# Choosing experts among 80 rank pairs instead of 256, with six row products moved into the stage of the choice

## The chip, the core and the metric

The kernel runs on one core of a Trainium2 chip. The core has five engines with an instruction queue each: TensorE (PE) for matrix products, VectorE (DVE) and ScalarE (ACT) for elementwise work, GpSimd (POOL) and SyncE (SP), which here mostly issue transfers. Sixteen DMA engines move data between HBM and the on-chip memory. The queues meet only at semaphores. The metric is the device time of one execution in microseconds (us); the median of three runs of the kernel before is 1907.45 us (1903.71, 1907.45, 1908.88).

## The reference

The kernel computes one decoder layer for 256 tokens of width 2048: an attention mixer, a cross-attention, and the part that matters here, a product-key retrieval over 128 x 128 = 16384 experts of one neuron each ("PEER"). Each of 8 heads scores 128 row keys and 128 column keys, keeps the 16 best of each, adds them in pairs, and keeps the 16 best of the 256 sums:

```python
s = jnp.einsum('thcd,hckd->thck', q, sub_keys)        # t tokens, h heads, c = row or column key
sv, si = lax.top_k(s, 16)
cand = (sv[:, :, 0, :, None] + sv[:, :, 1, None, :]).reshape(tb, PEER_HEADS, K * K)
cidx = (si[:, :, 0, :, None] * 128 + si[:, :, 1, None, :]).reshape(tb, PEER_HEADS, K * K)
top_v, top_j = lax.top_k(cand, 16)
eidx = jnp.take_along_axis(cidx, top_j, axis=-1)
gw = softmax(top_v)
a = gelu(einsum('td,thkd->thk', x, exp_u[eidx]))
out = einsum('thk,thkd->td', gw * a, exp_v[eidx])
```

Both lists are sorted downwards. A pair of ranks (i, j), counted from 0, has at least (i+1)(j+1)-1 pairs that are no smaller, so it can be among the 16 best only if (i+1)(j+1) is at most 16.

## The kernel before

**How the work is split.** For 192 of the 256 tokens the experts are computed densely: every expert is multiplied with every token on TensorE, and a gate matrix, zero except for the chosen experts, weighs the results. The other 64 tokens (the last of the upper half) are computed by rows: their 64 x 128 chosen experts are 64 columns of 128 (token, choice) pairs. For each column GpSimd issues an indirect transfer that gathers 128 rows of 2048 numbers (1 MB) from `peer_u`, VectorE multiplies them with the tokens' rows and sums (line 1705); then the same for `peer_v` (line 1711). These 128 "row products" are numbered 0 to 127. `gathers(upto)` issues on VectorE all row products up to a number, and it is called from many places of VectorE's program, which is what spreads them over the rest of the kernel. Three buffers (`BUFS = 3`) hold rows: the load of row n waits until product n-3 has been done (`row_used`), and product n waits for its load (`row_landed`). Loads 0 to 2 are issued as soon as the choice of the upper half is known.

**The stages from 640 us on.** TensorE first makes the key scores. Then it works through 40 early slots (`early_slot`, line 833), blocks of 128 experts for which one 1 MB tile each comes on SyncE's queue (eight buffers), 16 matmuls a slot. Beside the first 23 of them VectorE makes the choice, the upper half of the tokens first, then the lower (`for t in (1, 0)`): `best16` finds the 16 best of the key scores for 16 lists, the pair sums are made in `cand` (line 1730), `best16` finds the 16 best of 8 lists of 256 sums, and the index is taken apart in row and column rank and looked up. Then come `gathers(IN_EXP)`, that is row products 0 to 2, the sum and the division of the softmax, and `pick_ready`. TensorE, having done slots 0 to 22, waits for `pick_ready`, turns the choice (line 843), does slot 23, and then makes the gate matrix in 48 steps (line 853) from one-hot matrices that VectorE writes (lines 1787, 1790), a quarter of a slot behind each. After this stage the dense output products of the early experts run (lines 863 to 867, "V0"), and then 11 late groups of 8 blocks of experts, hidden and output products in turn (lines 931, 933, 863 to 867), for which ScalarE and VectorE split each tile into a high and a low part. All order is written by hand.

**The table of row products** says how many are done by which place:

| constant | place in VectorE's program | row products done by then |
|---|---|---|
| `IN_EXP = 3` | ahead of the softmax's sums | 3 |
| `IN_CHOICE = 4` | ahead of the one-hot stage | 4 |
| `IN_G = 15` | end of the one-hot stage | 15 |
| `IN_LOADING = 2` | between it and V0 | 17 |
| `IN_V0 = 20` | in V0 | 37 |
| `IN_LATE = 9` | in each late group, 3 in its first part (`IN_LATE_U`) | 46, 55, ... 127, then the last |

Of the kernel before, what the change touches and what calls it, by code (L numbers as in the profile page):

```python
# [14 lines left out]
F32 = mybir.dt.float32  # L15
F32R = mybir.dt.float32r
U32 = mybir.dt.uint32
ALU = mybir.AluOpType
# [3 lines left out]
P = 128  # L22
# [51 lines left out]
ND = 192  # L74
NS = T - ND
PAIRS = PEER_H * TOPK
GATHERS = PAIRS * NS // P
BUFS = 3

# [28 lines left out]


GELU_G = 7  # L110
GELU_I = 7
H2_AT = 31
V_FIRST = 5
IN_EXP, IN_CHOICE = 3, 4
IN_G, IN_LOADING, IN_V0, IN_LATE = 15, 2, 20, 9
IN_LATE_U = 3


# [14 lines left out]
def build(nc, a):  # L133
    with ExitStack() as ctx:
# [103 lines left out]
        with ExitStack() as c3:  # L238
            sv = sb("sv", [P, 16, TOPK], c=c3)
            si = sb("si", [P, 16, TOPK], U32, c3)  # L240
            sif = sb("sif", [P, 16, TOPK], F32, c3)
            tv = sb("tv", [P, TT, PEER_H, TOPK], c=c3)
            tj = sb("tj", [P, PEER_H, TOPK], U32, c3)
            tji = sb("tji", [P, 2, PEER_H, TOPK], U32, c3)
            tjf = sb("tjf", [P, 2, PEER_H, TOPK], F32, c3)
            pick = sb("pick", [P, TT, 3, PEER_H, TOPK], c=c3)
            eixf = sb("eixf", [P, PAIRS], c=c3)
            eix = sb("eix", [P, PAIRS], U32, c3)
            gsum = sb("gsum", [P, TT, PEER_H], c=c3)
            subk = sb("subk", [P, 16, P], c=c3)  # L250
            sc = sb("sc", [P, 16, P], c=c3)
# [51 lines left out]
            slot = split_b[:] if m % RH == 0 else split_a[:, m % RH - 1]  # L303
            return slot[:, 0, :], slot[:, 1, :]

        cand = pq[:, 0:8, :].rearrange("p h (i j) -> p h i j", i=TOPK)
        hot = pq[:, 8:16, :].rearrange("p h (i j) -> p h i j", i=TOPK)

        landed = [sem(f"landed{r}") for r in range(R)]
# [158 lines left out]
        def _(pool):  # L468
# [59 lines left out]
            for n in range(2 * GATHERS):  # L528
                if n >= BUFS:
                    pool.wait_ge(row_used, n - BUFS + 1)  # L530
                if n == 2 * BUFS:
                    pool.wait_ge(pick_ready, TT)
                    for half in range(2):
                        pool.dma_start(gpair[half * NS:(half + 1) * NS, :],
                                       pick[NS:P, 1, 2].rearrange("p h k -> p (h k)")[:, half * GATHERS:(half + 1) * GATHERS]
                                       ).then_inc(gpair_landed, 16)
                table, k = (a["peer_u"], n) if n < GATHERS else (a["peer_v"], n - GATHERS)
                pool.indirect_dma_start(rows[:, n % BUFS, :], None, table,  # L538
                                        bass.IndirectOffsetOnAxis(ap=eidx[:, k:k + 1], axis=0)).then_inc(row_landed[n % BUFS], 16)
# [776 lines left out]
        def _(dve):  # L1316
# [406 lines left out]
            for t in (1, 0):  # L1723
# [3 lines left out]
                       lambda b, i: sv[:, b, 8 * i:8 * i + 8], lambda b, i: si[:, b, 8 * i:8 * i + 8])  # L1727
                st.done(dve.tensor_copy(sif[:], si[:]))
                halves = sv[:].rearrange("p (h c) k -> p h c k", c=2)
                st.done(dve.tensor_tensor(cand, halves[:, :, 0, :].unsqueeze(3).broadcast_to(SQUARES),  # L1730
                                          halves[:, :, 1, :].unsqueeze(2).broadcast_to(SQUARES), ALU.add))
                st.settle()
                pairs = lambda h: cand[:, h].rearrange("p i j -> p (i j)")
                best16(PEER_H, pairs,
                       lambda h, i: tv[:, t, h, 8 * i:8 * i + 8], lambda h, i: tj[:, h, 8 * i:8 * i + 8])

                st.done(dve.tensor_copy(gsum[:, t], tv[:, t, :, 0]))
                st.done(dve.tensor_scalar(tji[:, 0], tj[:], 4, None, ALU.logical_shift_right))
                st.done(dve.tensor_scalar(tji[:, 1], tj[:], TOPK - 1, None, ALU.bitwise_and))
                st.settle()  # L1740
                st.done(dve.tensor_copy(tjf[:], tji[:]))
                spread = lambda ap: ap.unsqueeze(2).broadcast_to([P, PEER_H, TOPK])
                dve.tensor_tensor(tv[:, t], tv[:, t], spread(gsum[:, t]), ALU.subtract).then_inc(tv_ready, 1)
                st.settle()
# [256 lines left out]
```

## Time and profile before

| | |
|---|---|
| median of three runs | 1907.45 us |
| span of the profiled execution, first to last instruction | 1905.7 us |
| TensorE busy | 98% |
| VectorE busy | 77% |
| ScalarE busy | 44% |
| GpSimd busy | 18% |
| mean granted TensorE clock | 0.992 of full speed |
| bytes moved | 548.22 MB |

The profiled execution is given by its span alone; the time of a run that belongs to it stands nowhere. The span is 1.75 us below the median of the runs, which takes in the little that lies around it. "Busy" for TensorE counts matmuls whose ends are modelled, so it says that matmuls stood close together; whether the engine waited is read from the starts and from the view of the waits. The VectorE share is an average over stages: some two thirds of the span in the first stages, near nine tenths from 700 us on.

### The profile page before, as it was taken

To read this page: it belongs to the slowest core of one execution; us is meant where nothing else is said; L and a number is where in the kernel's file an instruction comes from. 1 tells how busy PE (TensorE), PEld (TensorE's weight loads), DVE (VectorE), ACT (ScalarE), POOL (GpSimd) and SP (SyncE) were. 2 spreads that over 40 slices of the span, in tenths; PEclk is the share of its full clock that TensorE was granted. 3 is DMA by queue.
4 is the path that set the end of the run, shared out by engine and by line. 5 is a ranking of instruction groups with operands and counts; after the bars stand their busy time and mean duration, and the time that the engine had idled before them with its cause. 6 is when DMAs were issued, how large, how long until landed. Compare 5 with 4: busy or idle time off the path is not lost.

```text
span 1905.7 us, 25814 instructions
## 1 busy us (share of the span) xinstructions
PE 1866.7 (98%) x10388; PEld 1638.1 (86%) x10388; DVE 1459.0 (77%) x1920; ACT 841.7 (44%) x1138; POOL 343.3 (18%) x216
## 2 busy tenths in 40 slices
PE   7999999999989999999999999999999999999997
PEld 6888888888778999999777889889899898898895
DVE  5444555567674599896888888988988989989886
ACT  4333455444443101223455455455455454454552
POOL 1000122000000001101333223322222323223200
PEclk9999999999989999999999999999999999999999
DMA  8445433755343766889999989999989999989881
GB/s 312 190 168 197 169 118 131 287 193 226 133 155 116 269 251 254 343 338 334 339 361 372 374 342 366 390 352 377 382 349 383 373 350 392 361 359 387 351 318 45
DMA packets 100199, 548.22 MB, mean 288 GB/s; under 512 B 8704, under 2 KB 33344, under 8 KB 35952
## 3 DMA queue, kind: packets, MB, share of 16 engines
q1 hardware_dynamic: 53424, 374.37, 51.5%
q0 software_dynamic: 20096, 147.04, 19.0%
q10 hardware_dynamic: 26560, 25.17, 4.3%
q8 instruction: 82, 1.34, 0.3%
q14 instruction: 37, 0.30, 0.0%
HBM read 530.74 MB, written 14.68 MB: 286 GB/s over the span
## 4 chain that ended last, share of the span: by engine, by line
PE 96%; DVE 1%; ACT 1%; DMA 1%; issue 1%; SPq 0%; POOL 0%; DVEq 0%; ACTq 0%
PE bank L931 14%; PE bank L833 11%; PE bank L569 11%; PE bank L586 9%; PE bank L933 7%; PE bank L864 6%; PE bank L863 6%; PE bank L867 6%; PE bank L865 6%; PE bank L866 6%; PE bank L571 5%; PE bank L853 2%; PE bank L799 1%; DMA ring_raw<-in_stream 1%; PE bank L611 1%
## 5 line engine op out<-in xcount | busy, mean ns | idle before, releaser
L569 PE MATMUL bank<-act_split,ring_hi 128*128 128x512 f32 x896 | 326.1, 406 | 13.9 <-DVE ring_lo L1337 8.0
L1326 DVE TENSOR_TENSOR ring_lo<-ring_raw,ring_hi 128x2048 fp32r<-128x2048 f32 (+1 forms) x94 | 206.5, 2200 | 142.8 <-ACT ring_hi L995 142.6
L1798 DVE TENSOR_TENSOR split_a<-experts,split_a 128x2048 fp32r<-128x2048 f32 x120 | 274.8, 2290 | 52.7 <-ACT split_a L1251 52.3
L1251 ACT CAST split_a<-experts 128x2048 fp32r<-128x2048 f32 x120 | 229.7, 1914 | 139.1 <-PE bank L867 138.4
L931 PE MATMUL bank<-h_split,split_a 128*128 128x384 f32 x944 | 270.8, 359 | 0.0
L571 PE MATMUL bank<-act_split,ring_lo 128*128 128x256 f32 x896 | 252.6, 282 | 0.0
L933 PE MATMUL bank<-h_split,split_a 128*128 128x192 f32 x944 | 236.3, 250 | 0.0
L538 POOL DMA_INDIRECT rows<-in_peer_u,eidx x64 | 139.7, 2183 | 448.3 <-DVE rows L1705 442.6
L538 POOL DMA_INDIRECT rows<-in_peer_v,eidx x64 | 151.1, 2361 | 370.3 <-DVE hrow L1711 346.6
L995 ACT CAST ring_hi<-ring_raw 128x2048 fp32r<-128x2048 f32 (+1 forms) x94 | 172.6, 1837 | 102.1 <-PE bank L586 66.0
L569 PEld LDWEIGHTS bank<-act_split,ring_hi 128*128 128x128 f32 x896 | 170.4, 190 | 54.0 <-DVE act_split L1337 8.0
L833 PE MATMUL bank<-h2T,experts 128*128 128x192 f32 x1280 | 216.3, 326 | 0.0
L833 PEld LDWEIGHTS bank<-h2T,experts 128*128 128x128 f32 x1280 | 206.9, 190 | 0.0
L933 PEld LDWEIGHTS bank<-h_split,split_a 128*128 128x128 f32 x944 | 180.3, 191 | 0.3
L931 PEld LDWEIGHTS bank<-h_split,split_a 128*128 128x128 f32 x944 | 177.1, 188 | 0.7
L571 PEld LDWEIGHTS bank<-act_split,ring_lo 128*128 128x128 f32 x896 | 171.2, 191 | 0.1
L1798 DVE TENSOR_TENSOR split_b<-experts,split_b 128x2048 fp32r<-128x2048 f32 x61 | 139.7, 2289 | 39.9 <-ACT split_b L1251 39.7
L586 PE MATMUL bank<-ring_hi,act_split 128*128 128x512 f32 x512 | 161.3, 394 | 0.0
L1251 ACT CAST split_b<-experts 128x2048 fp32r<-128x2048 f32 x61 | 116.7, 1913 | 82.3 <-PE bank L867 78.0
L1705 DVE SCALAR_TENSOR_TENSOR rows<-rows,hrow 128x2048 f32<-128x2048 f32 x64 | 146.1, 2286 | 3.6 <-DMA rows<-in_peer_u,eidx 3.5
L1711 DVE SCALAR_TENSOR_TENSOR hrow<-rows,wpair,hrow 128x2048 f32<-128x2048 f32 x63 | 147.8, 2347 | 0.0
L931 PE MATMUL bank<-h_split,split_b 128*128 128x384 f32 x464 | 134.1, 359 | 0.0
(273 smaller groups left out, 3449.3 us busy)
## 6 DMA issues: line engine op xcount, KB each, us to landing
experts<-in_stream SPq DMA_DIRECT2D x221, 1024.0 KB, 6.7
ring_raw<-in_stream SPq DMA_DIRECT2D x95, 1024.0 KB, 4.8
late_raw<-in_stream SPq DMA_DIRECT2D x35, 1024.0 KB
gate_matrix<-stage ACTq DMA_DIRECT2D x12, 1024.0 KB
gbuf<-gate_matrix ACTq DMA_DIRECT2D x16, 768.0 KB, 13.2
gb<-in_ln_g POOLq DMA_DIRECT2D x3, 1024.0 KB, 5.1
gb<-in_ln_b POOLq DMA_DIRECT2D x3, 1024.0 KB, 9.3
act_raw<-in_xT SPq DMA_DIRECT2D x4, 512.0 KB, 8.0
```

The lines of the kernel that those rows point to most:

```text
L538: pool.indirect_dma_start(rows[:, n % BUFS, :], None, table, bass.IndirectOffsetOnAxis(ap=eidx[:, k:k + 1], axis=0)).then_inc(row_landed[n ...
L569: pe.matmul(bank[n % 2][:, :], hi[:, k * P:(k + 1) * P], act_split[:, k].rearrange("p c t -> p (c t)"), start=(k == 0), stop=False, skip_g ...
L571: last = pe.matmul(bank[n % 2][:, 0:T], lo[:, k * P:(k + 1) * P], actT_hi[:, k, :], start=False, stop=(k == KO - 1), skip_group_check=True)
L586: last = pe.matmul(outs[t][:, :], act[x][:, k, t * P:(t + 1) * P], ring[w][:, r, j * 512:(j + 1) * 512], start=(q == 0 and j == 0 and n == 0),
L833: last = pe.matmul(bank[(N_U + k) % 2][:, 0:ND], experts[:, k % RP, ko * P:(ko + 1) * P], h2T[:, ko, :], start=(ko == 0), stop=(ko == KO - 1))
L931: pe.matmul(b[:, 0:2 * ND], hi[:, w], h2_split[:, ko].rearrange("p c t -> p (c t)"), start=(ko == 0), stop=False, skip_group_check=True)
L933: last = pe.matmul(b[:, 0:ND], lo[:, w], h2_split[:, ko, 0, :], start=False, stop=(ko == KO - 1), skip_group_check=True)
L995: act.copy(ring_hi[:, r, 0:n], ring_raw[:, r, 0:n]).then_inc(hi_ready, 1)
L1251: act.copy(split(m)[0], tile).then_inc(split_hi, 1)
L1326: dve.tensor_tensor(ring_lo[:, r, 0:n], ring_raw[:, r, 0:n], ring_hi[:, r, 0:n].bitcast(F32), ALU.subtract).then_inc(lo_ready, 1)
L1711: ins = dve.scalar_tensor_tensor(out=hrow[:], in0=rows[:, b, :], scalar=wpair[:, k:k + 1], in1=hrow[:], op0=ALU.mult, op1=ALU.add)
L1798: dve.tensor_tensor(lo, raw_slot(split_slot(m))[0], hi.bitcast(F32), ALU.subtract).then_inc(split_lo, 1)
```

## The change

The 256 sums of a head become 80. With `RUN = 8` the candidates are kept as 10 runs of 8: row rank 0 with all 16 column ranks (2 runs), row ranks 1 to 7 with column ranks 0 to 7 (7 runs), and row ranks 8 to 15 with column rank 0 (1 run). `best16` then works on 80 numbers a head, in 5 passes of 8 instructions as before. The position in the 80 has to be turned back into the two ranks, by six more small instructions. And the table of row products changes, so that nine of them (0 to 8) stand ahead of the softmax's sums instead of three; the one-hot stage has 12 instead of 11, V0 21 instead of 20, and a late group 8 instead of 9, with the last three in the last group. `GELU_I` moves the one activation over the summed row products to the place in group 7 behind the 64th product.

```diff
-GELU_I = 7
+GELU_I = 1
-IN_EXP, IN_CHOICE = 3, 4
-IN_G, IN_LOADING, IN_V0, IN_LATE = 15, 2, 20, 9
+IN_EXP, IN_CHOICE = 9, 10
+IN_G, IN_LOADING, IN_V0, IN_LATE = 22, 2, 21, 8
...
-        cand = pq[:, 0:8, :].rearrange("p h (i j) -> p h i j", i=TOPK)
+        cand = pq[:, 0:8, 0:CANDS].rearrange("p h (r c) -> p h r c", c=RUN)
...
-                if n == 2 * BUFS:
+                if n == 4 * BUFS:
                     pool.wait_ge(pick_ready, TT)
...
-                st.done(dve.tensor_tensor(cand, halves[:, :, 0, :].unsqueeze(3).broadcast_to(SQUARES),
-                                          halves[:, :, 1, :].unsqueeze(2).broadcast_to(SQUARES), ALU.add))
+                fronts, backs = halves[:, :, 0, :], halves[:, :, 1, :]
+                top, most = TOPK // RUN, [P, PEER_H, RUN - 1, RUN]
+                st.done(dve.tensor_tensor(cand[:, :, 0:top, :].rearrange("p h r c -> p h (r c)"), backs,
+                                          fronts[:, :, 0:1].broadcast_to([P, PEER_H, TOPK]), ALU.add))
+                st.done(dve.tensor_tensor(cand[:, :, top:RUNS - 1, :], fronts[:, :, 1:RUN].unsqueeze(3).broadcast_to(most),
+                                          backs[:, :, 0:RUN].unsqueeze(2).broadcast_to(most), ALU.add))
+                st.done(dve.tensor_tensor(cand[:, :, RUNS - 1, :], fronts[:, :, RUN:TOPK],
+                                          backs[:, :, 0:1].broadcast_to([P, PEER_H, RUN]), ALU.add))
...
-                st.done(dve.tensor_scalar(tji[:, 0], tj[:], 4, None, ALU.logical_shift_right))
-                st.done(dve.tensor_scalar(tji[:, 1], tj[:], TOPK - 1, None, ALU.bitwise_and))
+                st.done(dve.tensor_scalar(tji[:, 0], tj[:], 3, None, ALU.logical_shift_right))
+                st.done(dve.tensor_scalar(tji[:, 1], tj[:], RUN - 1, None, ALU.bitwise_and))
                 st.settle()
-                st.done(dve.tensor_copy(tjf[:], tji[:]))
+                st.done(dve.tensor_copy(tjs[:], tji[:]))
+                st.settle()
+                run, col, rank = tjs[:, 0], tjs[:, 1], tjf
+                st.done(dve.scalar_tensor_tensor(out=rank[:, 0], in0=run, scalar=float(RUNS - 1), in1=col, op0=ALU.is_ge,
+                                                 op1=ALU.mult))
+                st.done(dve.tensor_scalar(rank[:, 1], run, 1.0, float(RUN), ALU.is_equal, ALU.mult))
+                st.settle()
+                st.done(dve.tensor_tensor(col, col, rank[:, 0], ALU.subtract))
+                st.done(dve.tensor_scalar(run, run, 1.0, 0.0, ALU.subtract, ALU.max))
+                st.settle()
+                st.done(dve.tensor_tensor(rank[:, 0], rank[:, 0], run, ALU.add))
+                st.done(dve.tensor_tensor(rank[:, 1], rank[:, 1], col, ALU.add))
```

VectorE's order at the pair sums and the first of the five passes over them, in the kernel before (`pq` is the tile that holds `cand`, `sv` the key scores, `tv` and `tj` the best values and their places):

```order
L1730 TENSOR_TENSOR pq<-sv 128x2048
L1679 MAX tv<-pq 128x8 [waits dve_step]
L1679 MAX tv<-pq 128x8 x7
L1682 MAX_INDEX tj<-tv,pq 128x8 [waits dve_step]
L1682 MAX_INDEX tj<-tv,pq 128x8 x7
L1684 MATCH_REPLACE pq<-tv,pq 128x256 x8
```

and after the change:

```order
L1736 TENSOR_TENSOR pq<-sv 128x8x16
L1738 TENSOR_TENSOR pq<-sv 128x8x56
L1740 TENSOR_TENSOR pq<-sv 128x8x8
L1683 MAX tv<-pq 128x8 [waits dve_step]
L1683 MAX tv<-pq 128x8 x7
L1686 MAX_INDEX tj<-tv,pq 128x8 [waits dve_step]
L1686 MAX_INDEX tj<-tv,pq 128x8 x7
L1688 MATCH_REPLACE pq<-tv,pq 128x80 x8
```

One sum over 2048 numbers a partition became three over 128, 448 and 64; the passes have the same number of instructions, over 80 numbers instead of 256.

VectorE's order from the end of the choice on, in the kernel before (the row products are the rows with `rows,apair`; `TENSOR_TENSOR pick` raises `pick_ready`, for which TensorE waits):

```order
L1754 TENSOR_REDUCE pick<-pq 128x128 [waits dve_step]
L1705 SCALAR_TENSOR_TENSOR rows,apair<-rows,hrow 128x2048 [waits row_landed0,hrow_landed,dve_step]
L1705 SCALAR_TENSOR_TENSOR rows,apair<-rows,hrow 128x2048 [waits row_landed1]
L1705 SCALAR_TENSOR_TENSOR rows,apair<-rows,hrow 128x2048 [waits row_landed2]
L1767 TENSOR_REDUCE gsum<-pick 128x8 [waits te_done]
L1767 TENSOR_REDUCE gsum<-pick 128x8
L1769 RECIPROCAL gsum<-gsum 128x16 [waits dve_step]
L1772 TENSOR_TENSOR pick<-pick,gsum 128x128 [waits dve_step]
L1772 TENSOR_TENSOR pick<-pick,gsum 128x128
L1775 MEMSET fold 128x64
L1777 TENSOR_TENSOR fold<-ident 128x64 x2
L1705 SCALAR_TENSOR_TENSOR rows,apair<-rows,hrow 128x2048 [waits row_landed0]
```

and after the change, from the second row product on (the first stands just ahead, as before):

```order
L1709 SCALAR_TENSOR_TENSOR rows,apair<-rows,hrow 128x2048 [waits row_landed1]
L1709 SCALAR_TENSOR_TENSOR rows,apair<-rows,hrow 128x2048 [waits row_landed2]
L1709 SCALAR_TENSOR_TENSOR rows,apair<-rows,hrow 128x2048 [waits row_landed0]
L1709 SCALAR_TENSOR_TENSOR rows,apair<-rows,hrow 128x2048 [waits row_landed1]
L1709 SCALAR_TENSOR_TENSOR rows,apair<-rows,hrow 128x2048 [waits row_landed2]
L1709 SCALAR_TENSOR_TENSOR rows,apair<-rows,hrow 128x2048 [waits row_landed0]
L1709 SCALAR_TENSOR_TENSOR rows,apair<-rows,hrow 128x2048 [waits row_landed1]
L1709 SCALAR_TENSOR_TENSOR rows,apair<-rows,hrow 128x2048 [waits row_landed2]
L1788 TENSOR_REDUCE gsum<-pick 128x8 [waits te_done]
L1788 TENSOR_REDUCE gsum<-pick 128x8
L1790 RECIPROCAL gsum<-gsum 128x16 [waits dve_step]
L1793 TENSOR_TENSOR pick<-pick,gsum 128x128 [waits dve_step]
```

Eight row products stand here between the first one and the softmax's sums, where there were two, and the fourth to the ninth of them need loads into the three buffers that wait for the first to the sixth. On GpSimd the order of the loads is the same; only the small copy of the weights (`gpair`) moves from ahead of load 6 to ahead of load 12.

## Rows read from the trace of the kernel before

**Rows 1.** The page, busy time of each engine over the span.
```profile
PE 1866.7 (98%) x10388; PEld 1638.1 (86%) x10388; DVE 1459.0 (77%) x1920; ACT 841.7 (44%) x1138; POOL 343.3 (18%) x216
```

**Rows 2.** Waits of TensorE, 600 to 960 us: who for whom, total, times, longest.
```profile
PE bank L820 <- DVE pq L1332: 0.9, 1, 0.9
```

**Rows 3.** Windows: length, then busy us of each engine, granted clock, DMA share, GB/s.
```profile
800.00:820.00 20.00, 19.94 (x143) 19.23 (x142) 19.58 (x52) 5.90 (x11) 1.88 (x2) 1.00 0.92 354
1500.00:1600.00 100.00, 100.00 (x551) 86.78 (x550) 91.02 (x67) 49.19 (x55) 33.81 (x14) 1.00 0.95 378
```

**Rows 4.** Timeline of VectorE: start us, us, line, operation, tiles, count; choice of the upper half.
```profile
643.55 3.27 DVE L1679 MAX8 sv<-bank 128x8 f32<-128x128 f32 x16 [7.50 <-PE bank L820]
...
663.18 0.29 DVE L1728 CAST sif<-si 128x256 f32<-128x256 uint32 x1
663.39 2.28 DVE L1730 TENSOR_TENSOR pq<-sv 128x2048 f32<-128x2048 f32 x1
665.71 2.71 DVE L1679 MAX8 tv<-pq 128x8 f32<-128x256 f32 x8
...
680.93 0.17 DVE L1737 COPY gsum<-tv 128x8 f32<-128x8 f32 x1
...
681.61 0.28 DVE L1743 TENSOR_TENSOR tv<-tv,gsum 128x128 f32<-128x128 f32 x1
```

**Rows 5.** Timeline of VectorE after the choice; in brackets idle time and its releaser.
```profile
748.30 2.29 DVE L1705 SCALAR_TENSOR_TENSOR rows<-rows,hrow 128x2048 f32<-128x2048 f32 x1
...
754.95 0.48 DVE L1767 TENSOR_REDUCE gsum<-pick 128x8 f32<-128x128 f32 x2
...
755.74 0.49 DVE L1772 TENSOR_TENSOR pick<-pick,gsum 128x128 f32<-128x128 f32 x2
...
760.07 2.29 DVE L1705 SCALAR_TENSOR_TENSOR rows<-rows,hrow 128x2048 f32<-128x2048 f32 x1 [3.54 <-DMA rows<-in_peer_u,eidx]
...
764.38 1.11 DVE L1787 TENSOR_SCALAR oh<-iota_row,idxT 128x128 f32<-128x128 f32 x4 [2.01 <-ACT idxT L1220]
```

**Rows 6.** Timeline of GpSimd, 750 to 757 us: issues of the row loads.
```profile
750.87 2.75 POOL L538 DMA_INDIRECT rows<-in_peer_u,eidx  x1 [45.79 <-DVE rows L1705]
753.92 1.91 POOL L538 DMA_INDIRECT rows<-in_peer_u,eidx  x1 [0.30 <-issue]
756.14 0.94 POOL L538 DMA_INDIRECT rows<-in_peer_u,eidx  x1 [0.31 <-issue]
```

**Rows 7.** Row loads issued in 640:765, 756:756.5, 764:765, 828:829, one row each.
```profile
DMA to landing us min/median/max: 7.5/9.5/14.4
...
DMA to landing us min/median/max: 12.0/12.0/12.0
...
DMA to landing us min/median/max: 8.8/8.8/8.8
...
DMA to landing us min/median/max: 5.5/5.5/5.5
```

**Rows 8.** Timeline of TensorE around the turning of the choice.
```profile
762.96 0.82 PE L843 MATMUL bank<-ident,pick 128*128 128x128 f32 x6
763.61 5.37 PE L833 MATMUL bank<-h2T,experts 128*128 128x192 f32 x32
```

**Rows 9.** Windows, as in rows 3: the DMA engines before and while rows are loaded.
```profile
740.00:750.00 10.00, 10.00 (x64) 10.00 (x63) 9.86 (x5) 0.66 (x2) 0.00 (x0) 1.00 0.56 195
755.00:760.00 5.00, 5.00 (x32) 5.00 (x32) 1.46 (x10) 1.54 (x2) 1.77 (x2) 1.00 1.02 433
```

**Rows 10.** Two earlier waits of TensorE, and windows behind them.
```profile
80.16 0.50 PE L569 MATMUL bank<-act_split,ring_hi 128*128 128x512 f32 x1 [3.54 <-DVE qkT L1332]
...
82.00:85.00 3.00, 3.00 (x11) 2.54 (x10) 2.84 (x3) 0.43 (x1) 0.00 (x0) 0.50 1.03 429
...
537.10 1.11 PE L808 MATMUL bank<-ident,hres 128*128 128x128 f32 x4 [5.03 <-DVE hres L1627]
...
536.00:546.00 10.00, 6.80 (x25) 5.22 (x26) 8.78 (x14) 3.74 (x9) 0.00 (x0) 0.50 0.00 1
```

More of the change, by code:

```diff
@@ L76 @@
 PAIRS = PEER_H * TOPK
+RUN = 8
+RUNS = TOPK // RUN + RUN
+CANDS = RUNS * RUN
 GATHERS = PAIRS * NS // P
@@ L245, in build @@
             tjf = sb("tjf", [P, 2, PEER_H, TOPK], F32, c3)
+            tjs = sb("tjs", [P, 2, PEER_H, TOPK], F32, c3)
             pick = sb("pick", [P, TT, 3, PEER_H, TOPK], c=c3)
@@ L1729, in _ @@
                 halves = sv[:].rearrange("p (h c) k -> p h c k", c=2)
-                st.done(dve.tensor_tensor(cand, halves[:, :, 0, :].unsqueeze(3).broadcast_to(SQUARES),
-                                          halves[:, :, 1, :].unsqueeze(2).broadcast_to(SQUARES), ALU.add))
+                fronts, backs = halves[:, :, 0, :], halves[:, :, 1, :]
[6 more added lines that the diff above has]
+                                          backs[:, :, 0:1].broadcast_to([P, PEER_H, RUN]), ALU.add))
                 st.settle()
-                pairs = lambda h: cand[:, h].rearrange("p i j -> p (i j)")
+                pairs = lambda h: cand[:, h].rearrange("p r c -> p (r c)")
                 best16(PEER_H, pairs,
```

## The prediction

> **What bounds the kernel now.** I read the page's busy times first, then the waits of TensorE, then the timelines of VectorE, GpSimd and TensorE around the choice, and last single loads and the DMA windows. TensorE is busy for 98% of the span and VectorE for 77% [rows 1]. The reader is to see next that TensorE does not wait for VectorE where the change works: between 600 and 960 us it has a single wait of 0.9 us, at the key scores [rows 2], and in windows of the one-hot stage and of a late group it is busy for 19.94 of 20 us and for 100.00 of 100 us, while VectorE has 0.4 and 9 us to spare [rows 3]. So from the key scores to the end TensorE sets the time. VectorE's work there is cover: less of it brings nothing, and only what makes TensorE wait costs something. The change touches one place where TensorE waits for a result of VectorE, the choice (`pick_ready`), and the question is how late that comes.
>
> **The room at that place.** TensorE has done its 23 early slots and turns the choice at 762.96 us [rows 8]. VectorE starts the sums of the softmax at 754.95 and the last product that raises `pick_ready` for the lower half at 755.74, and is through with that one (half of 0.49 us) at about 756.05 [rows 5], so 1.1 us after it began the sums. The room is 762.96 - 756.05 = 6.9 us.
>
> **What the shorter choice saves.** The five passes of `best16` over 8 lists of 256 run from 665.71 to 680.93 us, 15.22 us; over 16 lists of 128 they run from 643.55 to 663.18, 19.63 us, or 9.82 for 8 lists [rows 4]. That is 5.40 us for 128 numbers, 0.0422 us a number; at 80 numbers it makes 9.82 - 48 x 0.0422 = 7.79 us, and saves 7.43. The bounds are 5.40 saved, if nothing gets shorter below 128, and 15.22 x 176/256 = 10.46, if time went with width alone; I take the line through the two measured widths. The pair sums take 2.32 us for 2048 numbers (663.39 to 665.71) [rows 4]; 640 numbers are 0.72 us of it, and with some 0.15 us for each of two more instructions 1.0, which saves 1.3. The six new small instructions are at most as long as the 128 x 128 one of 0.28 us [rows 4], 1.7 us together. Net 7.43 + 1.3 - 1.7 = 7.0 us for a half, 14.1 for both, with bounds of 10.0 and 20.1. The first row product, at 748.30 us before [rows 5], then starts at S = 734.2 (728.2 to 738.3).
>
> **What six more row products cost there.** Alone they are 6 x 2.22 us = 13.3 (the first three run from 748.30 to 754.95, that is to S + 6.65 [rows 5]), which would just fill what was saved. But rows 3 to 8 aren't there yet. Row 3 may be loaded only when product 0 is done. In the trace its load is issued at 750.87, 0.36 us after product 0, and product 3 starts at 760.07, having waited 3.54 us [rows 5, 6]: S + 11.8. Row 5 is issued at 756.14 [rows 6] and takes 12.0 us to land [rows 7], since it stands behind two others: 768.1, S + 19.8. In the kernel before this cost nothing, as products 4 and 5 came only in the one-hot stage. Now product 5 runs from S + 19.8 to S + 22.0, the load of row 8 is issued at S + 22.4, and product 8 waits for it. For that load I take 8.8 us, as the load of row 6 took, issued at 764.1 under the same conditions (one row ahead of it, tiles of the early slots beside it) [rows 7]. Row 8 lands at S + 31.2, its product ends at S + 33.4, and `pick_ready` comes 1.1 us later, at S + 34.5 = 768.7 us. TensorE turned the choice at 762.96: it waits 5.7 us. The bounds of this one unknown are the shortest and the longest load of rows in the trace, 5.5 and 14.4 us [rows 7]: a wait of 2.4 or 11.3 us. A second way to the same number is bandwidth. Ahead of the loads the DMA engines move 195 GB/s, with rows beside it 433 [rows 9]; the rows get 238 GB/s, 4.4 us for one of 1.05 MB, so row 8 lands 5 x 4.4 = 22 us behind row 3, at S + 33.8, and the wait is 8.3 us. I take 6, near the first way, which goes by single loads and not by a mean.
>
> The Trainium skill ("DMA: Bandwidth & Descriptors", the section on the anatomy of a SWDGE transfer) fits such a transfer at 2.0 us plus its bytes over 436 GB/s, an estimate of 4.4 us from issue to landing for a row tile, and with it there would be no wait at all. The seven loads issued before 765 us took 7.5 to 14.4 us, median 9.5 [rows 7], so the trace disagrees in this stretch; the case has its own chance below.
>
> **Behind the choice.** Product 9 stands ahead of the one-hot stage. Its row is issued when product 6 is done and takes no longer than row 8 did; TensorE needs 0.65 us for the turning and 5.2 for slot 23 before it wants the first one-hot (in the trace 763.61 with 5.37 us [rows 8]), VectorE began them at 764.38 [rows 5] that is 4.4 us ahead of the end of slot 23 for 1.7 us of work. Product 9 fits beside slot 23, cost 0; if its row takes as long as 14.4 us the cover is gone and up to 4 us are added. The twelfth product of the one-hot stage is one in four steps where there was almost one in four; VectorE has 0.4 of 20 us left there [rows 3], so I count 0, at most its 2.2 us. V0 and the late groups keep or lose VectorE work beside a full TensorE: 0. The last three products in the last group are as many as other groups have in the same part: 0.
>
> **The clock.** Behind a wait of 3.54 us the granted clock was 0.50 in the window of 82 to 85 us, behind one of 5.03 us it was 0.50 from 536 to 546 us [rows 10], the lower of the two levels (1.2 instead of 2.4 GHz). At half speed half of such a stretch is lost: 1.5 us in the first case, up to 5 in the second, less what falls into the wait itself. I take 2 us, nearer to the first, since the slots behind the wait are dense and the rest of the second stretch held more waits.
>
> **The sum.** 6 + 2 = 8 us on a profiled span of 1905.7. That span lies 1.75 us under the median; I put the sum on the median: 1907.45 + 8 = 1915.5 us. Nothing comes back later, as TensorE has no idle time behind it to give up.
>
> **The rivals.**
> - *The rows come in time (not slower).* If row loads take what the shortest took, 5.5 us [rows 7], row 5 lands at S + 13.3, product 5 ends at S + 15.5, row 8 lands at S + 21.4 and `pick_ready` comes at S + 24.7 = 758.9, 4 us ahead of need. Time as before, 1907.5. It speaks for it that the 5.5 us were measured only 60 us later, beside the same tiles; against it that no load of this stretch was that quick. A saving at its upper bound (S = 728.2) with loads of 8.8 us ends nearly here too: 762.7. The case decides where the loads of rows 3 to 8 come in under about 7.5 us each.
> - *The long wait.* The loads queue as rows 0 to 2 did (14.4 us for the last), or the passes over 80 numbers are no shorter than over 128 (S = 738.3): wait of 10 to 11 us, and a half-speed stretch of 10 us behind it, of which 4 are lost. Time 1907.45 + 11 + 4 = 1922.5.
> - *VectorE is a hidden bound of V0 and the late groups (faster).* 91 products stood behind V0 and 83 do now: 8 x 2.29 us [rows 5] = 18 us, if each is on the path, less the 8 of the choice: 1907.45 - 10 = 1897. Against it stand 100.00 of 100 us busy and no wait of TensorE [rows 2, 3]; for it only VectorE's 91%.
> - *The change doesn't shorten the choice at all* would be a wait above that of the long one; the instructions are over 80 numbers in the built order, so I count it with that case.
>
> **Chances.** Forecast 0.55, its own range 1911 to 1919. Rows in time 0.30. Long wait 0.10. VectorE hidden bound 0.05. A difference of 0.3% (5.7 us) is about what three runs with a spread of 5.2 us can tell from none. Slower by more than that: 0.47 of the forecast's 0.55 and the long wait, 0.57. Within 0.3%: the rows in time and the rest of the forecast, 0.38. Faster: 0.05. The range that holds 8 in 10 goes from 1906 (rows in time, and the scatter of the median below) to 1924 (the long wait).
>
> **What would show it.** In the profile after: the first row product near 734 us; on VectorE, two or three waits for the loads of rows among products 3 to 8, 10 to 15 us together; a row in the waits of TensorE, for VectorE's `pick` ahead of the turning of the choice, 4 to 8 us long, where there was none; a granted clock of 0.5 for a few us behind it; and TensorE's first one-hot product near 776 instead of 768.81. From there to the end the same distance as before. The forecast is wrong if the turning of the choice stands at 762.96 again, or if the distance from it to the end differs from before by more than 2 us beyond the half-speed stretch.

## The result, and the profile after

The changed kernel took 1919.01 us (median of five runs, 1916.01 to 1923.98), the kernel before beside it 1908.02 us (1903.71 to 1909.07). The ratio is 1.0069, with a 95% interval of 1.0053 to 1.0084: 11 us slower by the medians, and 13 us (10 to 16) by the ratio. Of all executions reported here and below one was slow, one of the ten of nine_to_seven, with 2296.59 us at a mean granted clock of 0.751, and its ratio leaves it out. The profiled execution of the changed kernel took 1919.47 us, its span is 1917.7 us, 12.0 us more than the span of before. The mean granted clock is 0.989.

The page after the change, busy us and share of the span of each engine, the line that answers to [rows 1]:

```profile
PE 1869.4 (97%) x10388; PEld 1641.3 (86%) x10388; DVE 1445.1 (75%) x1936; ACT 841.5 (44%) x1138; POOL 331.6 (17%) x216
```

VectorE has 14 us less to do and TensorE 3 us more, and the kernel is slower. The waits of TensorE from 600 to 960 us, as in [rows 2] (total us, times, longest):

```profile
PE bank L847 <- DVE pick L1793: 9.2, 1, 9.2
PE bank L824 <- DVE pq L1336: 0.9, 1, 0.9
```

The first line is new. TensorE stands for 9.2 us at the turning of the choice and waits for VectorE's `pick`. What VectorE waited for is in the view of all waits from 640 to 905 us:

```profile
DVE rows L1709 <- DMA rows<-in_peer_u,eidx: 17.8, 7, 4.6
```

Seven times, for 17.8 us in all, it waited for the load of a row; before it was once, for 3.54 us. Its timeline, with the idle time ahead of an instruction in brackets, to be set beside [rows 5]:

```profile
732.02 2.29 DVE L1709 SCALAR_TENSOR_TENSOR rows<-rows,hrow 128x2048 f32<-128x2048 f32 x1
...
743.36 2.29 DVE L1709 SCALAR_TENSOR_TENSOR rows<-rows,hrow 128x2048 f32<-128x2048 f32 x1 [4.61 <-DMA rows<-in_peer_u,eidx]
...
747.08 2.29 DVE L1709 SCALAR_TENSOR_TENSOR rows<-rows,hrow 128x2048 f32<-128x2048 f32 x1 [1.42 <-DMA rows<-in_peer_u,eidx]
...
752.51 2.29 DVE L1709 SCALAR_TENSOR_TENSOR rows<-rows,hrow 128x2048 f32<-128x2048 f32 x1 [3.14 <-DMA rows<-in_peer_u,eidx]
...
757.49 2.29 DVE L1709 SCALAR_TENSOR_TENSOR rows<-rows,hrow 128x2048 f32<-128x2048 f32 x1 [2.67 <-DMA rows<-in_peer_u,eidx]
...
762.46 2.29 DVE L1709 SCALAR_TENSOR_TENSOR rows<-rows,hrow 128x2048 f32<-128x2048 f32 x1 [2.67 <-DMA rows<-in_peer_u,eidx]
...
767.44 2.29 DVE L1709 SCALAR_TENSOR_TENSOR rows<-rows,hrow 128x2048 f32<-128x2048 f32 x1 [2.67 <-DMA rows<-in_peer_u,eidx]
...
770.45 0.49 DVE L1793 TENSOR_TENSOR pick<-pick,gsum 128x128 f32<-128x128 f32 x2
...
771.80 2.29 DVE L1709 SCALAR_TENSOR_TENSOR rows<-rows,hrow 128x2048 f32<-128x2048 f32 x1 [0.58 <-DMA rows<-in_peer_u,eidx]
```

Product 0 starts at 732.02, 1 and 2 follow, and then each of products 3 to 8 waits for its row. From product 5 on they start 4.97 us apart, though each takes 2.2 us. The loads on GpSimd (start us, duration us, and in brackets idle time and its releaser), as [rows 6]:

```profile
745.93 0.94 POOL L542 DMA_INDIRECT rows<-in_peer_u,eidx  x1 [5.13 <-DVE rows L1709]
749.65 0.94 POOL L542 DMA_INDIRECT rows<-in_peer_u,eidx  x1 [2.79 <-DVE rows L1709]
755.08 0.94 POOL L542 DMA_INDIRECT rows<-in_peer_u,eidx  x1 [4.50 <-DVE rows L1709]
760.06 0.94 POOL L542 DMA_INDIRECT rows<-in_peer_u,eidx  x1 [4.04 <-DVE rows L1709]
```

The load of row 8 is the one of 755.08. The landing times from issue, first for the loads issued from 734 to 766 us (shortest, median, longest) and then for row 8 alone, as [rows 7]:

```profile
DMA to landing us min/median/max: 8.7/11.6/12.8
...
DMA to landing us min/median/max: 12.3/12.3/12.3
```

Windows (length, busy us of TensorE, its weight loads, VectorE, ScalarE and GpSimd, granted clock, DMA share, GB/s), as [rows 9]:

```profile
745.00:750.00 5.00, 5.00 (x32) 5.00 (x32) 2.96 (x4) 0.33 (x1) 1.29 (x2) 1.00 1.02 428
755.00:760.00 5.00, 5.00 (x33) 5.00 (x32) 2.30 (x2) 0.33 (x1) 0.94 (x1) 1.00 1.00 419
765.00:770.00 5.00, 0.00 (x0) 0.00 (x0) 2.56 (x4) 0.00 (x0) 0.94 (x1) 0.50 1.01 419
770.00:775.00 5.00, 4.20 (x15) 4.21 (x16) 4.35 (x13) 0.96 (x2) 1.54 (x3) 0.50 0.97 395
```

The DMA engines are full, 419 to 428 GB/s, also from 765 to 770 us, when TensorE does nothing and frees no tile: the tiles of the early slots that still had been asked for kept coming. How the two streams shared them is in the view of the queues (packets, MB, share; `q0` carries the rows, `q1` the tiles), from 745 to 765 us and from 770 to 775:

```profile
q0 software_dynamic: 615, 4.43, 53.0%
q1 hardware_dynamic: 546, 4.04, 48.0%
...
q0 software_dynamic: 266, 1.96, 96.5%
q1 hardware_dynamic: 12, 0.01, 0.5%
```

They got about half each, 4.43 and 4.04 MB, and 1.05 MB each from 765 to 770 us too. Only from 770 us on were the tiles through and had the rows the engines to themselves. The granted clock is 0.50 in the last two of the windows above. The timeline of TensorE, as [rows 8]:

```profile
770.80 1.54 PE L847 MATMUL bank<-ident,pick 128*128 128x128 f32 x6 [9.22 <-DVE pick L1793]
772.13 6.87 PE L837 MATMUL bank<-h2T,experts 128*128 128x192 f32 x32
778.84 1.05 PE L857 MATMUL bank<-oh 128*128 128x128 f32 x8
```

The turning takes 1.33 us to its successor's start instead of 0.65, and slot 23 from 772.13 to 778.84, 6.71 us instead of the 5.20 from 763.61 to the first one-hot product at 768.81. So the lower clock level cost 2.2 us.

The sum of the two spans: the changed kernel had come to the key scores 1.5 us earlier, which nothing in the change explains (over the eleven profiles of this case that place lies anywhere from 637.78 to 645.00 us); the wait is +9.2, the clock +2.2; the first one-hot product is thus 10.0 us late (778.84 against 768.81), or 11.6 us late counted from the key scores. From there to the end it is 2.0 us longer (1138.9 against 1136.9), nearly all of it in V0; more on that below.

The choice itself got shorter as it was meant to. The five passes over the upper half's 8 lists, to be set beside [rows 4]:

```profile
662.82 1.25 DVE L1683 MAX8 tv<-pq 128x8 f32<-128x80 f32 x8
...
670.70 0.17 DVE L1747 COPY gsum<-tv 128x8 f32<-128x8 f32 x1
```

7.88 us instead of 15.22. From the first pass over key scores to product 0 it is 90.0 us (642.01 to 732.02) where it was 104.75 (643.55 to 748.30).

### The profile page after: what moved, and what is told of

It is laid out like the page before. It is cut to its first block, busy times and chain, and to the rows that moved or that the text cites. A ratio compares the mean times of both kernels' runs of the same rounds, so it can differ in the third digit from the quotient of the medians.

```text
span 1917.7 us, 25830 instructions
## 1 busy us (share of the span) xinstructions
PE 1869.4 (97%) x10388; PEld 1641.3 (86%) x10388; DVE 1445.1 (75%) x1936; ACT 841.5 (44%) x1138; POOL 331.6 (17%) x216
## 4 chain that ended last, share of the span: by engine, by line
PE 87%; DVE 7%; DMA 2%; ACT 1%; issue 1%; SPq 0%; POOL 0%; DVEq 0%; ACTq 0%
PE bank L935 14%; PE bank L573 10%; PE bank L590 9%; PE bank L937 7%; PE bank L868 6%; PE bank L871 6%; PE bank L869 6%; PE bank L867 6%; PE bank L870 6%; PE bank L575 5%; PE bank L837 5%; PE bank L857 2%; DMA rows<-in_peer_u,eidx 1%; PE bank L803 1%; DMA ring_raw<-in_stream 1%
## 5 line engine op out<-in xcount | busy, mean ns | idle before, releaser
L542 POOL DMA_INDIRECT rows<-in_peer_u,eidx x64 | 129.1, 2016 | 427.3 <-DVE rows L1709 423.8
L1709 DVE SCALAR_TENSOR_TENSOR rows<-rows,hrow 128x2048 f32<-128x2048 f32 x64 | 145.9, 2285 | 17.8 <-DMA rows<-in_peer_u,eidx 17.8
```

The costliest lines, as they stand in the source:

```text
L542: pool.indirect_dma_start(rows[:, n % BUFS, :], None, table, bass.IndirectOffsetOnAxis(ap=eidx[:, k:k + 1], axis=0)).then_inc(row_landed[n ...
```

## The experiments

All were compared with the kernel before on the same chip. The theory to be tested: TensorE waits for the choice, because six row products stand ahead of its last step whose rows aren't loaded yet, with three buffers and DMA engines that the tiles of the early slots share. The rivals: it is the work of six more products; it is the new choice; it is what was moved into V0; or the loads are slow by themselves.

| kernel | median us (runs) | before us | ratio, 95% interval | new wait of TensorE |
|---|---|---|---|---|
| changed kernel | 1919.01 (5) | 1908.02 | 1.0069, 1.0053 to 1.0084 | 9.2 |
| short_choice | 1904.38 (10) | 1905.51 | 0.9991, 0.9980 to 1.0002 | 0 |
| table_only | 1928.70 (4) | 1905.51 | 1.0108, 1.0088 to 1.0127 | 17.6 |
| nine_to_seven | 1908.11 (10) | 1905.51 | 1.0008, 0.9994 to 1.0021 | 0 |
| dummies | 1905.78 (10) | 1905.51 | 1.0001, 0.9990 to 1.0011 | 0 |
| thin_tiles | 1906.05 (10) | 1906.02 | 1.0002, 0.9991 to 1.0013 | 0 |
| nine_to_eight | 1914.57 (4) | 1906.02 | 1.0046, 1.0029 to 1.0063 | 4.6 |
| no_v_rows | 1906.87 (10) | 1906.02 | 1.0008, 0.9998 to 1.0017 | 0 |
| sums_first | 1917.87 (4) | 1906.02 | 1.0059, 1.0036 to 1.0082 | 9.6 |
| seven_rest_old | 1905.06 (12) | 1906.53 | 0.9998, 0.9986 to 1.0009 | 0 |

The profiles give a second measure that the scatter of the first 640 us doesn't touch: the distance from VectorE's first pass over the key scores (643.55 us in the kernel before) to TensorE's first one-hot product (768.81), and from there to the end.

| kernel | key scores to first one-hot, us | first one-hot to the end, us |
|---|---|---|
| before | 125.26 | 1136.9 |
| no_v_rows | 125.26 | 1137.9 |
| short_choice | 125.26 | 1137.8 |
| dummies | 125.25 | 1137.8 |
| seven_rest_old | 125.32 | 1136.8 |
| nine_to_seven | 125.26 | 1138.7 |
| thin_tiles | 125.26 | 1139.0 |
| nine_to_eight | 131.61 | 1139.3 |
| sums_first | 135.06 | 1141.0 |
| changed kernel | 136.83 | 1138.9 |
| table_only | 145.21 | 1138.2 |

Where TensorE has no new wait, the first distance is that of before within 0.1 us. The first five rows have 37 row products done by the end of V0, the others 45.

In the kernels of the experiments `GELU_I` goes with the table (7 with 37 products, 1 with 45), and in table_only so does the place of the copy of the weights.

**The two halves of the change apart: short_choice and table_only.** The first keeps the choice over 80 sums and takes the old table:

```diff
-IN_EXP, IN_CHOICE = 9, 10
-IN_G, IN_LOADING, IN_V0, IN_LATE = 22, 2, 21, 8
+IN_EXP, IN_CHOICE = 3, 4
+IN_G, IN_LOADING, IN_V0, IN_LATE = 15, 2, 20, 9
```

> The changed kernel with the old table of row products (3, 4, 15, 2, 20, 9), so the choice over 80 sums alone. Theory 1 (TensorE waits for the loads of rows 3 to 8): the first row product starts at 732 to 734 us as in the changed kernel, no row product waits ahead of the softmax's sums, TensorE doesn't wait for the choice, time as before within 0.2% (1906 to 1910): 15 us less work of VectorE are worth nothing. Theory 2 (TensorE waits because VectorE has six more products of work there, whatever the loads do): the same, as they are gone. Rival 3 (the dearer part of the change is the new choice itself): 5 us or more above before.

It can't be told from the kernel before. VectorE's timeline shows where its 15 us went, the third row product and then the softmax's sums:

```profile
733.00 2.29 DVE L1709 SCALAR_TENSOR_TENSOR rows<-rows,hrow 128x2048 f32<-128x2048 f32 x1
...
749.92 0.48 DVE L1788 TENSOR_REDUCE gsum<-pick 128x8 f32<-128x128 f32 x2 [14.63 <-ACT pick L1220]
```

They became 14.6 us of idle time, here ahead of ScalarE's exponentials, which are issued behind early slot 20. The new choice costs nothing and brings nothing. The other half is the kernel before with the new table:

```diff
-IN_EXP, IN_CHOICE = 3, 4
-IN_G, IN_LOADING, IN_V0, IN_LATE = 15, 2, 20, 9
+IN_EXP, IN_CHOICE = 9, 10
+IN_G, IN_LOADING, IN_V0, IN_LATE = 22, 2, 21, 8
```

> The kernel before with the new table of row products (9, 10, 22, 2, 21, 8), so the six products moved, behind the old, long choice. Theory 1: the choice comes as late behind the first row product (at 748.3) as in the changed kernel, 38.8 us, at 787; TensorE waits 22 to 24 us and loses 2 to 4 us at the lower clock level: 1933 to 1937. Theory 2: only the work counts, 748.3 + 9 x 2.22 + 1.1 = 769.4, a wait of 6.5 us and 2 of clock: 1916 to 1918.

The moved products are the loss: the wait of TensorE is

```profile
PE bank L843 <- DVE pick L1772: 17.6, 1, 17.6
```

and 1928.7 us is nearer to the 1933 to 1937 of theory 1 than to the 1916 to 1918 of theory 2, but under both bounds of the first, as the wait was 17.6 us and not 22 to 24. Its VectorE timeline says why:

```profile
769.52 2.29 DVE L1705 SCALAR_TENSOR_TENSOR rows<-rows,hrow 128x2048 f32<-128x2048 f32 x1 [2.36 <-DMA rows<-in_peer_u,eidx]
...
773.89 2.29 DVE L1705 SCALAR_TENSOR_TENSOR rows<-rows,hrow 128x2048 f32<-128x2048 f32 x1 [2.07 <-DMA rows<-in_peer_u,eidx]
...
776.36 2.29 DVE L1705 SCALAR_TENSOR_TENSOR rows<-rows,hrow 128x2048 f32<-128x2048 f32 x1 [0.17 <-DMA rows<-in_peer_u,eidx]
...
778.83 2.29 DVE L1705 SCALAR_TENSOR_TENSOR rows<-rows,hrow 128x2048 f32<-128x2048 f32 x1 [0.18 <-DMA rows<-in_peer_u,eidx]
```

Products 5 and 6 still waited 2.36 and 2.07 us, products 7 and 8 only 0.17 and 0.18. TensorE stood still long enough here for the tiles of its slots to run out, and then the rows had the DMA engines to themselves: from 775 to 780 us the queue of rows moved 1.29 MB and the queue of tiles nothing. So how long a load takes hangs on how long TensorE has been standing, which the expectation had left out.

**Work or loads: dummies.** The short choice with the old table, and ahead of the sums six instructions of a row product's size without a load:

```diff
             gathers(IN_EXP)
+            for n in range(6):
+                st.done(dve.scalar_tensor_tensor(out=pq[:, 8 * (n % 2):8 * (n % 2) + 8, :].rearrange("p h k -> p (h k)"),
+                                                 in0=hrow[:], scalar=1.0, in1=hrow[:], op0=ALU.mult, op1=ALU.mult,
+                                                 accum_out=eixf[:, n:n + 1]))
+                st.settle()
```

> The short choice with the old table of row products, and six instructions on VectorE ahead of the softmax's sums of the size of a row product (2048 numbers, multiply and sum) that take the tokens' rows twice and need no load; their result isn't used. Theory 1 (loads): VectorE is through with them and the sums at 732 + 9 x 2.25 + 1.1 = 753.5, TensorE doesn't wait, time as before within 0.2%. Theory 2 (the work itself, or VectorE's use of memory beside TensorE): TensorE waits 5 us or more, time 1914 and more.

The first and the last of the six, and the sums behind them:

```profile
735.68 2.28 DVE L1787 SCALAR_TENSOR_TENSOR pq<-hrow 128x2048 f32<-128x2048 f32 x1
...
747.34 2.29 DVE L1787 SCALAR_TENSOR_TENSOR pq<-hrow 128x2048 f32<-128x2048 f32 x1
...
750.48 0.48 DVE L1793 TENSOR_REDUCE gsum<-pick 128x8 f32<-128x128 f32 x2 [0.84 <-ACT pick L1220]
```

They were through by 749.6, filling just the time that the shorter choice had freed; TensorE didn't wait and the time is that of before (1.0001). The work of six products alone costs nothing. It is the wait for their rows.

**What makes the loads late: thin_tiles.** The changed kernel, in which the tiles of the early slots are loaded only in their first 128 of 2048 columns, from the ninth tile on. The rest of each tile is left out, so the results are wrong:

```diff
                 tile, landing, _ = raw_slot(n)
-                sp.dma_start(tile, a["stream"][S_U0 + n]).then_inc(landing, 16)
+                part = slice(0, P if n < N_EARLY else 2048)
+                sp.dma_start(tile[:, part], a["stream"][S_U0 + n][:, part]).then_inc(landing, 16)
```

> The changed kernel with the loads of the early slots' tiles 8 to 39 and of V0's tiles (all loads on SyncE's queue from the ninth expert tile to the last early one) cut to the first 128 of 2048 columns, so the tiles are wrong from there on; all instructions of the engines stay. It takes away what the row loads share the DMA engines with. Theory 1a (rows 3 to 8 are late because both streams together fill the DMA engines, 420 to 430 GB/s in the profile after): the loads land 6 to 8 us after their issue instead of 9 to 13, product 8 ends near 757, TensorE doesn't wait, time as before the change, 1904 to 1909. Theory 1b (the loads take that long by themselves, issue and round trip): they stay near 12 us, TensorE waits 9 us, 1916 to 1918.

The expectation names V0's tiles too, but the edit reaches only the 40 tiles of the early slots (`N_EARLY` is 40); those of V0 stayed whole, 1024 KB each in the trace.

Products 3 and 8, and the last step of the choice:

```profile
741.89 2.29 DVE L1710 SCALAR_TENSOR_TENSOR rows<-rows,hrow 128x2048 f32<-128x2048 f32 x1 [3.17 <-DMA rows<-in_peer_u,eidx]
...
756.58 2.29 DVE L1710 SCALAR_TENSOR_TENSOR rows<-rows,hrow 128x2048 f32<-128x2048 f32 x1 [0.30 <-DMA rows<-in_peer_u,eidx]
...
759.60 0.49 DVE L1794 TENSOR_TENSOR pick<-pick,gsum 128x128 f32<-128x128 f32 x2
```

and the landing times of the loads issued from 734 to 766 us:

```profile
DMA to landing us min/median/max: 5.6/6.4/7.6
```

6.4 us instead of 11.6, `pick_ready` some 1.4 us ahead of TensorE, no wait, and a ratio of 1.0002. The rows alone now kept the DMA engines full (share 1.00), and products 4 to 6 started 2.8 and 2.7 us apart instead of 4.97:

```profile
745.00:750.00 5.00, 5.00 (x32) 5.00 (x31) 4.25 (x4) 0.33 (x1) 1.33 (x2) 1.00 1.00 375
```

The lateness of the rows in the changed kernel is the sharing of full DMA engines. A part of it stays without the tiles: product 3 still waited 3.17 us, for a load that can't be issued before product 0 is done.

**One product less at a time: nine_to_eight and nine_to_seven.**

```diff
-IN_EXP, IN_CHOICE = 9, 10
-IN_G, IN_LOADING, IN_V0, IN_LATE = 22, 2, 21, 8
+IN_EXP, IN_CHOICE = 8, 9
+IN_G, IN_LOADING, IN_V0, IN_LATE = 21, 2, 22, 8
```

> The changed kernel with eight row products ahead of the softmax's sums and nine ahead of the one-hot stage, the one taken out in V0 (table 8, 9, 21, 2, 22, 8). Theory 1: rows come 5 us apart, so the choice comes 5 us earlier than with nine: a wait of 4 to 4.5 us, 1 to 2 us at the lower clock level, 1911 to 1913 against 1905.5 to 1908 before. Rival (the wait is a matter of a threshold, as of the clock alone, and not of each row): near 1906 or near 1917.

The wait of TensorE

```profile
PE bank L847 <- DVE pick L1793: 4.6, 1, 4.6
```

is half that with nine, and the window behind it has a clock between the levels:

```profile
765.00:770.00 5.00, 4.84 (x22) 4.85 (x23) 3.82 (x11) 0.96 (x2) 0.97 (x2) 0.66 1.01 418
```

The time, 8.5 us above before (ratio 1.0046), was above the 1911 to 1913 expected. The expectation had left out what follows the choice: in the profile 4.6 us of waiting and 1.8 of clock make the first one-hot product 6.35 us late, and 1.4 to 2.4 us come behind it. With seven and eight (table 7, 8, 20, 2, 23, 8):

> The changed kernel with seven row products ahead of the softmax's sums instead of nine and eight ahead of the one-hot stage instead of ten; the two are put in V0 (table 7, 8, 20, 2, 23, 8). Theory 1: rows 3 to 6 come as in the changed kernel, product 6 ends near 759.7, the choice is there at 760.9, just when TensorE comes (761.6): a wait of 0 to 1 us; with 1 to 3 us more in V0 1908 to 1911. Rival 3 (V0 is where time is lost, some 1.8 us for each row product more, as seen from the one-hot stage to the late groups): 1913 and more without any wait for the choice.

Product 6 and the last step of the choice in VectorE's timeline:

```profile
753.67 2.29 DVE L1709 SCALAR_TENSOR_TENSOR rows<-rows,hrow 128x2048 f32<-128x2048 f32 x1 [2.67 <-DMA rows<-in_peer_u,eidx]
...
756.69 0.49 DVE L1793 TENSOR_TENSOR pick<-pick,gsum 128x128 f32<-128x128 f32 x2
```

came while TensorE was still at its slots, and its time can't be told from before (1.0008, interval to 1.0021), with three products more in V0 than before. So each product ahead of the sums beyond the seventh costs 4.6 us of waiting, and not the 2.2 us of its work. V0 as the dear place, with 5 us or more, falls; about 1 us of it stays (below).

**Is it the place of the choice, or the rows? sums_first.** The changed kernel with the sums moved ahead of products 3 to 8, and ten products ahead of the one-hot stage as in the changed kernel:

```diff
-IN_EXP, IN_CHOICE = 9, 10
+IN_EXP, IN_CHOICE = 3, 10
...
-                if k == CHOICE_S - 4:
+                if k == CHOICE_S - 8:
```

> The changed kernel with the softmax's sums moved ahead of products 3 to 8 (table 3, 10, 22, 2, 21, 8) and ScalarE's exponentials behind early slot 16 instead of 20, so that they don't hold VectorE; ten products ahead of the one-hot stage as in the changed kernel. Theory 1 (what counts is when the last of the ten rows has landed and been used): TensorE turns the choice without a wait near 761.5, but waits 7 to 9 us for the first one-hot, which stands behind product 9; 1915 to 1918. Rival (what counts is only that the choice hung on the rows): no wait worth naming, 1905 to 1909.

The wait of TensorE is now at the first one-hot product:

```profile
PE bank L857 <- DVE oh L1811: 9.6, 1, 9.6
```

and on VectorE the choice was ready early, but product 9 and the one-hots behind it were not:

```profile
737.00 0.49 DVE L1793 TENSOR_TENSOR pick<-pick,gsum 128x128 f32<-128x128 f32 x2
...
770.52 2.29 DVE L1709 SCALAR_TENSOR_TENSOR rows<-rows,hrow 128x2048 f32<-128x2048 f32 x1 [2.68 <-DMA rows<-in_peer_u,eidx]
...
772.74 1.11 DVE L1808 TENSOR_SCALAR oh<-iota_row,idxT 128x128 f32<-128x128 f32 x4
```

The wait moved from one place to the next and stayed as long (9.6 us). It isn't enough to take the choice out from behind the rows; the products have to be fewer before TensorE needs anything of VectorE.

**Could the late groups give anything back? no_v_rows.** The kernel before without row products 64 to 127 (the output of the 64 tokens is left out):

```diff
-            for n in range(2 * GATHERS):
+            for n in range(GATHERS):
...
-                while seen < min(upto, 2 * GATHERS):
+                while seen < min(upto, GATHERS):
...
```

> The kernel before without row products 64 to 127 and their loads, so the 64 tokens' output is left out; the late groups 8 to 15 have no row products any more, 64 x 2.35 = 150 us less on VectorE. Theory (TensorE alone sets the time there, so that the product taken out of each late group can give nothing back): time as before within 0.3%. Rival (VectorE paces the late groups without showing as a wait): 10 us or more faster.

The window of a late group, to be set beside [rows 3]:

```profile
1500.00:1600.00 100.00, 100.00 (x565) 88.02 (x564) 61.91 (x55) 49.80 (x58) 0.00 (x0) 1.00 0.67 235
```

VectorE is busy for 61.91 us of 100 instead of 91.02, and TensorE for 100.00 as before. The time is that of before (1.0008, 0.9998 to 1.0017). 150 us of VectorE's work in the late groups are worth nothing, so one row product less in each of them can't be worth anything.

**The best of both: seven_rest_old.** Seven and eight products at the choice, the old table behind the one-hot stage, so that four products leave that stage (7, 8, 15, 2, 20, 9):

> The short choice with seven row products ahead of the softmax's sums, eight ahead of the one-hot stage and from its end on the old table (7, 8, 15, 2, 20, 9): four products leave the one-hot stage, where each holds TensorE up by 0.27 us (1.49 for 1.30 and 0.97 for 0.89 in the profile of before), and V0 and the late groups stay as they were. Theory 1 (the shorter choice has room for the rows that land in time, and TensorE's time is all that counts): no wait for the choice, 1 us below before, ratio 0.9995, hardly to be told from 1. Rival (the shorter choice is worth its 15 us of VectorE somewhere after all): 3 us or more below before.

0.9998, with an interval of 0.9986 to 1.0009: in the time the microsecond hoped for can't be told from none. In the profile it is there: from the first one-hot product to the first product of V0 it is 127.48 us, where the four others with the old table take 128.50 to 128.54, and the six with one row product more in that stage 128.75 to 128.78 (130.88 in sums_first, whose stage begins at the lower clock). That is 0.26 us a row product, as expected. No kernel here has a time that can be told to be below that of before.

## Why the prediction was right

The forecast was 1915.5 us, slower by 8 us, from a new wait of TensorE at the choice; measured were 1919.0 us and 11 us, in the range of 1906 to 1924. The mechanism is the one forecast, in the place forecast, and two experiments that take it away in different ways (dummies, thin_tiles) bring the time back to that of before. One term of the sum was too small, and 1919.0 stands at the upper edge of the forecast's own range (1911 to 1919); the wait of 9.2 us is nearer to the 10 to 11 of the long wait than to the forecast 6. Among the signs named ahead, the waits of VectorE were more (six among products 3 to 8, 17.2 us together, for two or three of 10 to 15), that of TensorE longer than 4 to 8 us, and the first one-hot product came at 778.84 for a forecast near 776.

- **TensorE bounds the kernel, and less work of VectorE brings nothing.** Right but for the one-hot stage, where a row product costs 0.26 us (seven_rest_old): short_choice, and no_v_rows for the late groups, show it. The rival of VectorE as a hidden bound falls with it.
- **The saving.** Forecast 14.1 us over both halves, measured 14.7; 7.79 us for the passes over 80 numbers, measured 7.88. The line through the widths of 128 and 256 held at 80.
- **The rows up to the sixth.** Product 3 was forecast at S + 11.8 and came at S + 11.3, product 5 at S + 19.8 and came at S + 20.5.
- **The load of row 8 is the term that was mis-sized.** It was taken as 8.8 us, after the load of row 6 in the kernel before, and took 12.3. "Under the same conditions" was the mistake: row 6 of before had one row ahead of it, which landed 4.0 us after its issue, and the next load was issued only at 778.49. Row 8 had two ahead, which landed 2.4 and 7.4 us after its issue, and one behind it at 760.06. The second way of the same paragraph, by bandwidth, gave 8.3 us of waiting against a measured 9.2, and was the better one; it too gave the rows too much, 4.4 us each for a measured 4.97. At 424 GB/s 4.97 us are 2.1 MB, one row and one tile: while both were asked for, rows got half (4.43 MB to 4.04), not what the tiles left over. The wait was forecast as 6 us and is 9.2.
- **The clock.** Forecast 2 us, measured 2.2, on a stretch of the lower level around the end of the wait.
- **Behind the choice.** Product 9 fitted beside slot 23, as forecast. The forecast of 0 for the rest is not quite what the profile shows: to the end 2.0 us were added, which is just the limit that the prediction set itself: 0.2 of them in the one-hot stage with its twelfth product and 1.7 in V0. A part of these are two short waits at the end of V0, which the profile of before lacks, in the view of the waits from 1055 to 1110 us:

```profile
PEld bank L935 <- DVE hres L1883: 0.7, 1, 0.7
PEld bank L867 <- DVE w_split L1835: 0.5, 1, 0.5
```

Here TensorE's weight loads waited 0.7 and 0.5 us for VectorE, near a row product. Such waits stand in all six profiles with 45 products done by the end of V0 and in none of the five with 37. The other microsecond isn't from the change: V0 took 183.61 us in the profile of before, but 184.65 to 184.69 in the four others with the old table, against 185.32 in the changed kernel. Measured against no_v_rows, short_choice and dummies (1137.8 to 1137.9 us from the first one-hot product to the end) the change costs about 1 us behind the choice. Why V0 was 1 us shorter in that one execution was not found out.
- **The rival of rows in time** falls: the quick loads of 5.5 us were single ones, in a stage where a row is asked for every 9 us. The Trainium skill ("DMA: Bandwidth & Descriptors", the section on the anatomy of a SWDGE transfer) puts such a transfer at 2.0 us plus its bytes over 436 GB/s, an estimate of 4.4 us for a row. The runs disagree: even in thin_tiles, with the tiles nearly gone, the shortest load took 5.6 us.

## What to carry to other kernels

Work put into the free time of an engine brings its transfers along: time the loads that it waits for, with the buffers that there are and with what else uses the DMA engines then, and count a row of such loads by bandwidth, with an equal share for each stream, as the two here had, and not by one load that was seen alone. Where TensorE is packed, time saved on another engine is worth little or nothing by itself (15 us nothing at the choice, 150 us nothing in the late groups, four row products 1 us in the one-hot stage), and whatever is moved into it should end before the place where TensorE next waits for that engine. It is best tried one item at a time: here seven products brought no wait, and the eighth and ninth 4.6 us of waiting each.

## What the runs showed of the hardware

Two streams that asked the DMA engines for more than they carried shared them about equally (4.43 and 4.04 MB in 20 us, a row and a tile every 4.97 us at 419 to 428 GB/s). The queue of tiles kept its share for some 9 us after TensorE had stopped at 761.58 us: 1.05 MB from 765 to 770 us, and 0.01 MB in the next five.

An issue of a row load took GpSimd 0.94 us, and 2.75 us where VectorE was already in a row product when it began: the one of 750.87 in [rows 6] ended at 753.62, 0.8 us behind the end of product 1 (750.52 with 2.29 us). An issue that began first wasn't held up. In thin_tiles the one of 756.55, 0.03 us ahead of product 8 (756.58), took 0.93 us:

```profile
756.55 0.93 POOL L543 DMA_INDIRECT rows<-in_peer_u,eidx  x1 [2.84 <-DVE rows L1710]
```

A wait of 4.6 us brought a short stretch at the lower clock level (0.66 over the window of 5 us behind it) and one of 9.2 us two windows at 0.50.
